# Eight-core mLSTM/HGRN2 encoder step: which PSUM bank a norm transpose takes, when the second norm is scaled, and how far apart recurrence steps stand

**Profiler page.** The page is one execution under the profiler, slowest core; times in us unless marked ns, Lnnn a source line. Parts: engine busy times, 40 slices in busy tenths (PEclk is TensorE's granted clock), DMA queues, the critical chain, the costliest instruction groups (busy, mean ns, idle before and its releaser), DMA issues.

```text
span 3964.8 us, 55928 instructions; the slowest of 8 cores (3946.8 to 3964.8 us)
## 1 busy us (share of the span) xinstructions
PE 3865.8 (98%) x22890; PEld 1893.5 (48%) x22890; DVE 1382.1 (35%) x2502; ACT 1330.5 (34%) x2505; POOL 261.5 (7%) x496
## 2 busy tenths in 40 slices
PE   7889999999999999999999999999999999999998
PEld 3444444444454444444544444454444455555554
DVE  4335764125234422243344222233542421411112
ACT  4445775104343322124333321152443311111112
POOL 0000000000000000000000000000000000000000
PEclk9999999999999999999999999999999999999999
DMA  9975579998989899998899899998998897777775
GB/s 191 200 181 141 117 155 203 193 177 152 179 167 166 155 158 194 188 186 156 166 166 165 159 177 196 184 178 153 186 166 160 173 205 135 133 141 136 134 132 129
DMA packets 122845, 657.47 MB, mean 166 GB/s; under 512 B 15012, under 2 KB 37540, under 8 KB 51940
## 3 DMA queue, kind: packets, MB, share of 16 engines
q0 software_dynamic: 70848, 514.92, 76.7%
q1 hardware_dynamic: 33000, 117.28, 8.8%
q10 hardware_dynamic: 18748, 21.70, 2.1%
HBM read 1106.84 MB, written 58.74 MB: 294 GB/s over the span
## 4 chain that ended last, share of the span: by engine, by line
PE 87%; DMA 7%; DVE 3%; ACT 3%; issue 1%; POOL 0%; ACTq 0%; SPq 0%; POOLq 0%; DVEq 0%
PE psb L928 49%; PE psb L948 31%; DMA wslot<-wu 5%; PE psb L936 2%; PE psb L945 1%; DMA hg<-xp 1%; ACT aa L106 1%; PE psb L1046 1%; DMA xt<-xp 1%; ACT rr L106 1%; DMA iS<-aa 0%; DMA fS<-aa 0%; DVE rr L94 0%; DVE rr L91 0%; PE psb L1108 0%
## 5 line engine op out<-in xcount | busy, mean ns | idle before, releaser
L928 PE MATMUL psb<-ht,wslot 128*128 128x512 bf16 x4096 | 901.7, 381 | 10.6 <-DMA wslot<-wu 10.6
L948 PE MATMUL psb<-wslot,aa 128*128 128x512 bf16 x4096 | 900.7, 379 | 0.0
L928 PE MATMUL psb<-uh,wslot 128*128 128x512 bf16 x4032 | 889.0, 380 | 0.0
L928 PEld LDWEIGHTS psb<-ht,wslot 128*128 128x128 bf16 x4096 | 399.5, 98 | 489.9 <-issue 24.6
L948 PEld LDWEIGHTS psb<-wslot,aa 128*128 128x128 bf16 x4096 | 395.6, 98 | 464.9 <-issue 2.2
L928 PEld LDWEIGHTS psb<-uh,wslot 128*128 128x128 bf16 x4032 | 389.9, 98 | 458.1 <-issue 4.6
L1937 POOL DMA_DIRECT2D wslot<-wu x488 | 259.2, 536 | 3646.9 <-PE psb L928 1602.9
L91 DVE TENSOR_TENSOR xt<-psb,xt 128x512 f32<-128x512 f32 x320 | 221.2, 691 | 701.5 <-PE psb L948 701.3
L106 ACT ACTIVATE rq<-psb 128x512 f32<-128x512 f32 x256 | 152.6, 596 | 717.0 <-PE psb L928 708.7
L91 DVE TENSOR_TENSOR rr<-psb,aa 128x512 f32<-128x512 f32 x128 | 88.5, 692 | 500.3 <-PE psb L928 500.3
L106 ACT ACTIVATE aa<-psb 128x512 f32<-128x512 f32 x160 | 95.3, 596 | 497.2 <-PE psb L928 491.5
(11 more groups left out here) (227 smaller groups left out, 2822.1 us busy)
## 6 DMA issues: line engine op xcount, KB each, us to landing
wslot<-wu POOLq DMA_DIRECT2D x488, 1024.0 KB, 15.3
xt<-xp SPq DMA_DIRECT2D x25, 1024.0 KB, 22.3
yp<-xt SPq DMA_DIRECT2D x12, 1024.0 KB, 12.8
ht<-hS SPq DMA_DIRECT2D x20, 512.0 KB, 11.9
fS<-aa SPq DMA_DIRECT2D x8, 1024.0 KB
rr<-fS ACTq DMA_DIRECT2D x16, 512.0 KB, 16.2
vS<-aa SPq DMA_DIRECT2D x8, 512.0 KB
kS<-aa SPq DMA_DIRECT2D x8, 512.0 KB, 10.6
```

The lines of the kernel that those rows point to most:

```text
L928: ins = nc.tensor.matmul(out, lhsT=w(kw0 + i, j * 128, (j + 1) * 128), rhs=src[:, :, kc, :] if src.blocked else src[:, kc, 0:n], start=(i ...
L948: ins = nc.tensor.matmul(PSF(bank_of(g), 0, 512, m), lhsT=src[:, b, kc, :] if src.blocked else src[:, kc, b * m:(b + 1) * m], rhs=w(kc, 0, ...
```

**Starting point.**

- median of 3 runs: 3990.49 us (3983.03 to 4106.4)
- profiled execution, its own time: 3965.85 us
- its span, slowest core (core 6): 3964.8 us
- spans of the eight cores: 3946.8 to 3964.8 us
- mean granted TensorE clock, eight cores: 0.992 to 0.995
- busy: TensorE / VectorE / ScalarE / GpSimd: 98% / 35% / 34% / 7%
- chain that ended last: TensorE / DMA / VectorE / ScalarE: 87% / 7% / 3% / 3%

**Reference program.**

```python
def _layer(x, conv_prev, C0, n0, m0, S0, lb, ...):
    h = _rmsnorm(x, g_mix)
    proj = h @ w_in                                      # (B,T,N_IN)
    qk_pre, v_m, o_m, if_pre, f_h, i_h, q_h, g_h, gate_a, gate_b = jnp.split(proj, pts, axis=-1)
    # mixer A: mLSTM, chunkwise recurrence over blocks of frames
    qk = jax.nn.silu(_causal_conv(qk_pad, w_conv, b_conv))
    hm, C1, n1, m1 = _mlstm_chunkwise(q_m, k_m, vm, ig, lf_m, C0, n0, m0)
    hm = _rmsnorm(hm, g_mnorm).reshape(B, T, D_M) * jax.nn.sigmoid(o_m.astype(f32))
    y_a = hm.astype(x.dtype) @ w_branch_a
    # mixer B: HGRN2, chunkwise recurrence over blocks of frames
    oh, S1 = _hgrn2_chunkwise(qh, k_h, vh, lf_h, S0)
    oh = _rmsnorm(oh.reshape(B, T, D_H), g_hnorm) * jax.nn.silu(g_h.astype(f32))
    y_b = oh.astype(x.dtype) @ w_branch_b
    u = jax.nn.sigmoid(gate_a) * y_a + jax.nn.sigmoid(gate_b) * y_b
    x = x + u @ w_out
    h2 = _rmsnorm(x, g_ffn)                              # the "second norm"
    x = x + jnp.square(jax.nn.relu(h2 @ w_ff1)) @ w_ff2
```

**Change tried.**

- `xbank`, which gives a norm transpose its bank, went round 4, 5, 6, 7 (leaving out 7 while a flag is set). Now every step that uses one of these banks records it, and the transpose takes the bank whose last record is oldest, leaving out 7 while the flag is set. The flag is now set until the recurrence's denominator step has been put down; before it was cleared at the second numerator step.
- The second norm of tiles 0 to 2 was four norm blocks, each scale step with two beats of waiting and two transposes. Now blocks 0 and 1 are scaled as soon as their last output-projection group is put down, and a new generator puts down the eight transposes, scaling blocks 2 and 3 when the transposes of blocks 0 and 1 have been put down.
- Tile 0's gates start after 4 beats in place of 6; the sample tile's gates no longer wait four pulls at first. In tile 0, `rh.norm` of blocks 0 and 1 comes one beat later and `rh.score` of blocks 2 and 3 one beat earlier. In the tiles other than 0 and 3 the second `rm.state` has one more wait. The sample tile's `rh.decay` yields after two of its three steps in place of one.

```diff
--- before.py
+++ after.py
@@ -150,8 +150,8 @@
 UB = {"K": U_K, "Q": U_Q, "V": U_V, "QH": U_QH, "IH": U_IH, "FH": U_FH}
 P12U = [("V", 0), ("K", 0), ("V", 1), ("K", 1), ("QH", 0), ("Q", 0), ("QH", 1), ("Q", 1), ("IH", 0), ("IH", 1), ("FH", 0), ("FH", 1)]
 LAG = {"rm.score": 1, "rm.num": 1, "rm.state": 1, "rm.turn": 1, "rh.score": 2, "rh.out": 1, "rh.norm": 1}
-LONGER = {}
 FILL = [(0, 5), (5, 9), (9, 12)]
+BANKS = {"g": (7,), "rm.score": (4, 5, 6), "rm.num": (4, 5, 7), "rm.state": (4, 5, 7), "rm.turn": (6,), "rh.score": (4, 5), "rh.out": (6, 7), "rh.norm": (5,)}
 
 
 class Tile:
@@ -170,6 +170,7 @@
 
     steps, groups, order = [], [], []
     lanes = {"a": [], "n": []}
+    banks = [4, 5, 6, 7]
     bg = {"acc": 0.0, "last": "n", "beat": 0, "rush": False, "den": False}
     count = {"conv": 0, "bank": 0, "p": 0, "s": 0}
     last = {}
@@ -216,11 +217,18 @@
         groups.append((m, evac))
         return len(groups) - 1
 
+    def rec(*step):
+        steps.append(step)
+        if step[0] in BANKS:
+            used = BANKS[step[0]]
+            if step[0] == "rm.num" and step[3]:
+                used = (6, 4, 7)
+            banks.extend(used)
+
     def xbank():
-        count["bank"] = (count["bank"] + 1) % 4
-        if count["bank"] == 3 and bg["den"]:
-            count["bank"] = 0
-        return 4 + count["bank"]
+        free = [k for k in (4, 5, 6, 7) if k != 7 or not bg["den"]]
+        banks.append(min(free, key=lambda k: max(i for i, v in enumerate(banks) if v == k)))
+        return banks[-1]
 
     def norm_block(job):
         steps.append(("norm.scale", job))
@@ -257,10 +265,27 @@
             steps.append(("h.store", T))
 
     def norm2(T, b, at_once):
+        if T.id < 3:
+            if b < 2:
+                steps.append(("norm.scale", ("n2", T, b, None, None, None)))
+            elif b == 3:
+                lanes["n"].append(norm2_rest(T))
+            return
         block = norm_block(("n2", T, b, None, None, None))
         if at_once:
             next(block)
         lanes["n"].append(block)
+
+    def norm2_rest(T):
+        jobs = [("n2", T, b, None, None, None) for b in range(4)]
+        for b in range(4):
+            for half in range(2):
+                steps.append(("norm.turn", jobs[b], half, xbank()))
+                yield
+            if b < 2:
+                steps.append(("norm.scale", jobs[b + 2]))
+            for _ in range(1 if b != 1 else 2):
+                yield "w"
 
     def finish(blocks):
         bg["rush"] = True
@@ -433,9 +458,9 @@
     def rm_gates(T):
         if T.id == 0:
             start = bg["beat"]
-            while not bg["rush"] and bg["beat"] < start + 6:
+            while not bg["rush"] and bg["beat"] < start + 4:
                 yield "w"
-        for _ in range(4):
+        for _ in range(4 if T.p else 0):
             yield "w"
         steps.append(("g.load", T))
         for _ in range(2):
@@ -452,35 +477,39 @@
             steps.append(("g", T, k))
             yield
         yield "w"
-        steps.append(("g", T, 5))
+        rec("g", T, 5)
         yield
 
     def behind(T, kind, b, i=0):
         if T.id == 0 or T.id == 3 and kind[:2] == "rm":
             start = bg["beat"]
-            while not bg["rush"] and bg["beat"] < start + LAG[kind] + LONGER.get((kind, b, i), 0):
+            more = 1 if T.id == 0 and kind == "rh.norm" and b < 2 else -1 if T.id == 0 and kind == "rh.score" and b > 1 else 0
+            while not bg["rush"] and bg["beat"] < start + LAG[kind] + more:
                 yield "w"
+        elif kind == "rm.state" and i:
+            yield "w"
 
     def rm_block(T, b):
         yield from behind(T, "rm.score", b)
-        steps.append(("rm.score", T, b))
+        rec("rm.score", T, b)
         yield
         if T.id in (1, 2):
             yield "w"
         for hp in range(2):
             yield from behind(T, "rm.num", b, hp)
-            steps.append(("rm.num", T, b, hp))
-            bg["den"] = hp == 0
+            rec("rm.num", T, b, hp)
+            bg["den"] = True
             yield
         steps.append(("rm.den", T, b))
         yield
+        bg["den"] = False
         steps.append(("rm.scale", T, b))
         for hp in range(2):
             yield from behind(T, "rm.state", b, hp)
-            steps.append(("rm.state", T, b, hp))
+            rec("rm.state", T, b, hp)
             yield
         yield from behind(T, "rm.turn", b)
-        steps.append(("rm.turn", T, b))
+        rec("rm.turn", T, b)
         yield
 
     def rh_block(T, b):
@@ -488,22 +517,22 @@
         for u in range(2):
             for k in range(3):
                 steps.append(("rh.decay", T, b, u, k))
-                if T.p or k == 2:
+                if T.p or k > 0:
                     yield
             if sp:
                 yield "w"
             yield from behind(T, "rh.score", b, u)
-            steps.append(("rh.score", T, b, u))
+            rec("rh.score", T, b, u)
             yield
             if sp:
                 yield "w"
             yield from behind(T, "rh.out", b, u)
-            steps.append(("rh.out", T, b, u))
+            rec("rh.out", T, b, u)
             yield
         if sp:
             yield "w"
         yield from behind(T, "rh.norm", b)
-        steps.append(("rh.norm", T, b))
+        rec("rh.norm", T, b)
         yield
 
     def rec_p(T):
```

**After the run.** New time over old: 0.9956, so close to no change.

| | before | after |
|---|---|---|
| median | 3988.2 us | 3970.57 us |
| ratio | | 0.9956 [0.9941, 0.997] |
| same kernels again, on another chip | 3987.18 us | 0.9952 [0.9936, 0.9969] |

The change makes the kernel some 17 us (0.4%) faster. In some executions the cores of one die or of both ran at a lower granted clock, and the time was up to 4620.85 us; ratios leave these executions out, and mean spans the dies concerned. The two profiled executions don't show the gain side by side: the one of before (3965.85 us) is shorter than every timed execution beside it (3983 us and more). Which chip it ran on is not known, but chips differ: on one the kernel before takes 3969.78 us, on others 3986 to 3988.

What follows compares the result with a forecast made beforehand. TensorE was taken to bound the kernel, with 99 us idle in all. Waits of 4.9 + 5.7 + 6.3 + 4.9 = 21.8 us were within reach, two thirds (about 15) kept: 3975 us against 3990, range 3957 to 3993.

Steps and rivals of the forecast that it cites:

- Only waits of TensorE can move, all idle time is 99 us, so nothing over 2% is to be had.: Whole kernel: TensorE busy 3865.8 of 3964.8 us, so reordering returns at most 99 us plus little clock; over 2% faster: 0.01.
- The denominator's wait of 4.9 us goes with the new bank rule.: A norm transpose waited 4.9 us for the denominator to leave its bank; bank choice and longer flag should remove that.
- Scaling two blocks ahead takes most of 5.7 us.: Second norm's transposes waited 5.7 us for scaled rows in hg; about two blocks of dense work before each should remove most.
- One more beat takes half or more of 6.3 us (norm sum) and 4.9 us (normaliser).: HGRN2 norm sum waited 6.3 us in four places, state products 4.9 us in ten; one more beat removes half or more.
- New waits of a microsecond or so, two thirds of 21.8 us kept.: Of 21.8 us within reach, about 15 kept; steps moved in tile 0 and the samples' start meet microsecond waits each.
- The 11.3 us behind the load of x stays.: The largest single wait, 11.3 us for uh, follows a 37.06 us load of x that scaling and banks don't bring sooner.
- A few microseconds of clock come back from 200 to 300 us if the denominator's wait goes, or are lost if the earlier gates make a longer stall.: In that stretch the clock was 0.93, TensorE busy 86.55 of 100 us; a few us could return or be lost.
- On the other side, tile 0's earlier gates stall in the thin stretch, to 4000 us.: Tile 0's recurrence, two beats sooner, waits on loads and VectorE before 400 us; clock falls, 4000 us; over 2% slower: 0.02.
- two groups of about 11 us of waits in the forecast: One: denominator's bank 4.9 us and second norm's scaled rows 5.7; other: HGRN2 norm sum 6.3 and state products 4.9.

**Why the forecast of some 15 us held, and which of its terms were wrong.**

**The main cause.** The gain is that of the bank rule and the second norm. Each alone made the kernel faster, 0.9974 [0.9951, 0.9997] and 0.9971 [0.9951, 0.9992], and the two without any new spacing gave 0.9951 [0.9936, 0.9965], as much as the whole change (0.9956 [0.9941, 0.997], and 0.9952 on a second chip). The new spacing of the recurrence steps alone gave 0.999 [0.996, 1.0021].

The new spacing nets to little because its parts pull apart. Added to the bank rule and the second norm on the same chip, the spacing outside tile 0 (one more wait before the second state product of tiles 1 and 2, and the samples' new spacing) made the mean span of a core 9.6 us shorter, 3941.7 to 3932.1 us, and the time some 7 us less (executions of 3946.8 to 3952.7 us without it, 3939.6 to 3947.0 with it). In tile 0, starting the gates two beats earlier made it longer: with the gates alone put back after six beats it was 5.7 us shorter than with the whole change, 3955.1 to 3949.4 us, though the slowest core, which is the metric, gained nothing from that.

Where the time went, as means over the eight cores of one profiled execution each, in us; "before" is the kernel before in its second profile, taken where it takes 3986 us, the next three have one part of the change alone, and the last column is the whole change:

| TensorE waits for | before | bank rule | second norm | spacing | whole |
|---|---|---|---|---|---|
| weights | 35.0 | 34.0 | 34.0 | 40.5 | 39.1 |
| tile 0's first norm, at the start | 17.8 | 17.5 | 17.6 | 17.4 | 18.3 |
| tile 2's x scaled (load of x) | 6.7 | 5.1 | 5.3 | 7.2 | 8.1 |
| a bank for a transpose | 7.6 | 0 | 11.1 | 5.0 | 0 |
| the second norm's scaled rows | 5.7 | 5.7 | 1.1 | 5.7 | 1.1 |
| the HGRN2 norm sum | 6.3 | 6.3 | 4.7 | 1.7 | 1.7 |
| the normaliser (state products) | 4.9 | 4.9 | 3.4 | 1.4 | 0 |
| a transpose's bank (state products) | 0 | 0 | 0 | 4.5 | 4.6 |
| the samples' score | 3.3 | 3.3 | 3.3 | 0 | 0 |
| decayed keys' transposes | 2.1 | 2.3 | 2.5 | 6.9 | 4.8 |
| all waits | 98.3 | 90.2 | 90.7 | 95.3 | 83.0 |
| TensorE busy | 3863.4 | 3861.4 | 3860.0 | 3862.6 | 3857.9 |
| mean span | 3976.1 | 3965.9 | 3965.0 | 3972.0 | 3955.1 |

The mean span fell by 21.0 us: 15.3 of waits and 5.5 of busy time. The same matmuls are busy for less time because the clock falls less often: the mean granted clock of the eight cores rose from 0.9918 to 0.9930, which by an estimate is 4.8 us of the 3863 busy ones. One place is seen in the traces: with the second norm's part alone, the 3.66 us wait for tile 1's scaled rows is gone, and ten microseconds that ran at a granted clock of 0.83 run at 1.00.

The Trainium skill (TensorE: Matmul & The Clock Gate, "A second HAM failure mode: psum-queue depth-cycling") tells of another kernel in which frequent short idle times between groups of matmuls made the clock go down and up. The trace agrees as far as the clock dips around a short idle time, 0.83 with 3.66 us of wait.

Point by point:

- *Only waits of TensorE can move, all idle time is 99 us, so nothing over 2% is to be had.* Right in its bound: TensorE is busy for 97% of the mean span before and after. But waits were not all that moved: 5.5 of the 21.0 us are busy time, where the forecast put the clock at "a little".
- *The denominator's wait of 4.9 us goes with the new bank rule.* Right, and the term was too small: it was read from one core. Over eight cores, transposes waited 5.1 us for the denominator and 2.5 us for ScalarE's reading of a bank, 7.6 in all, and all of it went.
- *Scaling two blocks ahead takes most of 5.7 us.* Right: 1.1 us is left. The term was too small again: alone this part made the mean span of a core 9.1 us shorter. 4.6 us of that are the wait, and in its profile TensorE was busy 3.4 us less, since the wait also brought a lower clock behind it; the rest is in other waits, which changed both ways.
- *One more beat takes half or more of 6.3 us (norm sum) and 4.9 us (normaliser).* The waits went, 6.3 to 1.7 and 4.9 to 0, but **as a term of the sum this step failed**. It was half of what was called within reach (11.2 of 21.8 us), and the spacing alone was worth 3.2 us on the mean span of a core and nothing that could be told in the time. It brought new waits: with the spacing alone 4.5 us of a state product for a bank, 4.8 more for the decayed keys, and 5.5 more for weights. The failure is tile 0's: there the norm sum's 4.6 us (the 1.7 that are left are the samples', whose norm sum was not moved) were traded for 4.6 us of a state product and nearly 5 us of the decayed keys. Outside tile 0 the term was too small, as 3.3 us in which the samples' score waited were not counted and went too.
- *New waits of a microsecond or so, two thirds of 21.8 us kept.* The new waits are larger, 4.6 us in one place, and that the total came out is luck in part: two terms were too small and one too large.
- *The 11.3 us behind the load of x stays.* Right: the mean of that wait was 6.7 us before and 8.1 after.
- *A few microseconds of clock come back from 200 to 300 us if the denominator's wait goes, or are lost if the earlier gates make a longer stall.* Both happened, and they cancelled. From 200 to 420 us the mean granted clock was 0.970 before, 0.986 with the bank rule alone, 0.958 with the spacing alone, and 0.966 with the whole change (single profiles; the load of x moves this figure too). What was kept came back elsewhere, as around tile 1's second norm: 0.979 to 1.000 from 1740 to 1840.
- *On the other side, tile 0's earlier gates stall in the thin stretch, to 4000 us.* The stall is real, 4.6 us at tile 0's first state step, which goes when the gates start after six beats again; it is a wait for VectorE to empty a transpose's bank, not for a load. Putting the gates back changed the ratio from 0.9952 to 0.9955, so the stall was not seen to set the time, though the mean span of a core fell by 5.7 us.

What stays open: the whole change without tile 0's new spacing took 0.9932 [0.9916, 0.9947] on the chip where the kernel before takes 3969.78 us, more than the whole change reached elsewhere. On another chip neither half of that spacing, put back alone, moved the time. Whether both halves together cost something, or that chip gives more of every gain, was not tried.

**What to carry to other kernels.**

A wait is worth its own length plus the lower clock behind it, and minus what the next wait takes back: of two groups of about 11 us of waits in the forecast, the one that was removed by having operands and banks ready sooner gave more than its length (18.8 us on the mean span of a core), and the one that was removed by moving steps a beat gave almost nothing in all. Split by place, that second group paid outside tile 0 (9.6 us on the mean span of a core) and met new waits in tile 0, so a change of spacing is best tried tile by tile. Read a wait on all cores before it goes into a sum: the denominator's was 2.9 to 7.2 us by core. And compare two traces only when the kernel before takes the same time on both chips.

**What the runs showed of the hardware.**

- Chips differ more than this change moves: the kernel before took 3969.78 us (median) on one chip and 3986.47 and 3987.18 on two others. In the traces the dense groups that wait most for weights (L928 before) did so for 12.2 us per core in the first profile of before (3965.85 us), for 21.4 in the second (3987.81 us).
- The load of tile 2's x goes with the order of the cores. In the eleven profiles the slowest core waited 7.9 to 15.3 us for its scaled rows, the fastest 0.2 to 3.8 us; in the changed kernel's profile the fastest core (3939.0 us) waited 1.1 us and the slowest (3968.8 us) 12.6. In three of the eleven another core waited longer than the slowest. So the slowest core, which is the metric, tends to be one whose load comes late, and the change does not touch that; that the load sets the order was not tried by a run of its own.
